# The down projection's first two token groups as seven block products, the third group plain and last

**Profile.** One profiled execution on the slowest core, in us unless ns is written; L12 is line 12 of the kernel. 1 busy time (PEld: TensorE's weight loads), 2 busy tenths in 40 slices (PEclk: granted clock), 3 DMA queues, 4 the chain that ended last, 5 costly groups with the idle time before them and its releaser, 6 DMA issues.

```text
span 2085.4 us, 28974 instructions
## 1 busy us (share of the span) xinstructions
PE 2031.3 (97%) x9990; PEld 1623.2 (78%) x9990; DVE 1307.6 (63%) x1761; ACT 822.4 (39%) x1361; POOL 486.8 (23%) x339
## 2 busy tenths in 40 slices
PE   7999999999989999999999999999999999999996
PEld 6778887655667788788888888888888888887885
DVE  6799834888767855886665566556653543434546
ACT  6222212444467811363443344334433433424223
POOL 4112203666721134111122112211200100102101
PEclk9999999999999999999999999999999999999998
DMA  5151667411089241212211121211156544341103
GB/s 186 66 162 70 203 177 199 81 45 45 18 173 196 67 171 61 91 36 66 70 49 62 65 69 47 65 65 65 45 197 236 186 141 158 129 150 32 41 31 121
DMA packets 83264, 215.79 MB, mean 103 GB/s; under 512 B 26624, under 2 KB 27008, under 8 KB 83200
## 3 DMA queue, kind: packets, MB, share of 16 engines
q1 hardware_dynamic: 82336, 213.85, 33.4%
q10 hardware_dynamic: 864, 1.13, 0.1%
HBM read 156.75 MB, written 58.20 MB: 103 GB/s over the span
## 4 chain that ended last, share of the span: by engine, by line
PE 76%; DVE 9%; issue 7%; ACT 2%; POOL 2%; DMA 2%; SPq 1%; ACTq 0%; POOLq 0%; DVEq 0%
PE ps L326 22%; PE ps L328 22%; PE ps L327 22%; DVE qstd L748 2%; PE ps L1291 2%; POOL key_sum L1147 1%; DVE qt L761 1%; PE ps L1237 1%; DMA raw<-in_w 1%; PE ps L1325 1%; PE ps L1245 1%; DMA KLB<-qkl 1%; PE ps L1301 1%; DVE WL L322 1%; PE ps L1209 1%
## 5 line engine op out<-in xcount | busy, mean ns | idle before, releaser
L326 PE MATMUL ps<-NH,WH 128*128 128x512 f32 x840 | 334.3, 398 | 19.5 <-DVE WL L731 9.6
L327 PE MATMUL ps<-NL,WH 128*128 128x512 f32 x840 | 331.0, 394 | 0.0
L328 PE MATMUL ps<-NH,WL 128*128 128x512 f32 x840 | 330.9, 394 | 0.0
L2477 DVE TENSOR_TENSOR NL<-raw,NH 128x1024 fp32r<-128x1024 f32 x66 | 82.3, 1247 | 197.6 <-ACT NH L2330 197.6
L326 PE MATMUL ps<-NL,NH 128*128 128x512 f32 x528 | 205.9, 390 | 0.2
L326 PEld LDWEIGHTS ps<-NH,WH 128*128 128x128 f32 x840 | 160.2, 191 | 58.3 <-DVE NL L725 10.7
L327 PE MATMUL ps<-NH 128*128 128x512 f32 x528 | 205.5, 389 | 0.0
L328 PE MATMUL ps<-NL 128*128 128x512 f32 x528 | 205.4, 389 | 0.0
L326 PE MATMUL ps<-NH,AH 128*128 128x512 f32 x528 | 205.4, 389 | 0.0
L327 PE MATMUL ps<-NL,AH 128*128 128x512 f32 x528 | 205.4, 389 | 0.0
L328 PE MATMUL ps<-NH,AL 128*128 128x512 f32 x528 | 205.4, 389 | 0.0
(11 more groups left out here) (253 smaller groups left out, 4105.9 us busy)
## 6 DMA issues: line engine op xcount, KB each, us to landing
raw<-in_w SPq DMA_DIRECT2D x102, 512.0 KB, 3.4
A_raw<-in_wu SPq DMA_DIRECT2D x84, 256.0 KB, 2.6
act<-ca SPq DMA_DIRECT2D x22, 768.0 KB, 3.3
NH<-act SPq DMA_DIRECT2D x66, 256.0 KB, 3.4
xst<-in_xT SPq DMA_DIRECT2D x24, 256.0 KB, 3.6
H<-in_xT SPq DMA_DIRECT2D x8, 768.0 KB, 8.9
H<-hT SPq DMA_DIRECT2D x8, 768.0 KB, 6.4
out_yT<-H SPq DMA_DIRECT2D x24, 256.0 KB, 2.1
```

The lines of the kernel that those rows point to most:

```text
L326: nc.tensor.matmul(out, wh, xh, start=first, stop=False, skip_group_check=onto)
L327: nc.tensor.matmul(out, wh, xl, start=False, stop=False, skip_group_check=onto)
L328: return nc.tensor.matmul(out, wl, xh, start=False, stop=last, skip_group_check=onto)
L2477: nc.vector.tensor_tensor(NL[:, 2 * s:2 * s + 2, cols(g)], raw[:, s, :].rearrange("p (a n) -> p a n", a=2), NH[:, 2 * s:2 * s + 2, cols(g) ...
```

**Old kernel.**

| what | before |
|---|---|
| median of 3 runs | 2090.98 us (2089.92 to 2092.71) |
| span of the profiled execution | 2085.4 us |
| TensorE busy (PE) | 2031.3 us, 97% |
| VectorE busy (DVE) | 1307.6 us, 63% |
| ScalarE busy (ACT) | 822.4 us, 39% |
| GpSimd busy (POOL) | 486.8 us, 23% |
| HBM traffic | 156.75 MB read, 58.20 MB written |
| down projection in the trace | first matmul at 1531.80 us, last starts at 1892.66 us |

**Computes.**

```python
D_MODEL, D_FF, PLE_DIM = 1024, 2816, 256
...
    h = h + mixed @ w_out[i]
    n2 = _rmsnorm(h, ffn_norm[i])
    u = _dwconv_centred(n2 @ w_up[i], conv_w[i], conv_b[i])
    a, g = jnp.split(u, 2, axis=-1)
    h = h + (a * jax.nn.gelu(g, approximate=True)) @ w_down[i]
    gate = jax.nn.sigmoid(_rmsnorm(h, ple_norm[i]) @ w_ple_gate[i])
    h = h + gate * (p[i] @ w_ple[i])
return _rmsnorm(h, final_norm)
```

**Modification.** Write the first two groups' inputs as B, split by inner tile (even, odd) and by group (0, 1), and the down weights as W, split by output half (0, 1) and by inner tile (even, odd). The 2 x 2 block product of W and B is then computed with seven block products P1 to P7 instead of eight. Their operands are blocks or sums and differences of blocks: S1 to S4 of weights and T1 to T4 of inputs, which GpSimd forms. The 11 inner pairs are taken in four chunks of 2, 3, 3 and 3; each chunk runs all seven products, each over four banks of 128 outputs, and each product's banks are evicted and added to a running total in SBUF (`z_total`). Two sets of four banks and two sets of split buffers alternate. After the last chunk the third group runs plain, over eight banks as before, and between its tiles VectorE combines the seven totals with the residual into the four output corners, and ScalarE and GpSimd do the squares of groups 0 and 1. The code of the down projection, until now in loops on TensorE, is written out straight. The norm sums of group 0 move to the start of the next stage. The diff, cut to its core:

```diff
+        RA, RB, EX = over("RA", B0, [4, T], F32), over("RB", B0, [4, T], F32, KT * T * 4), over("EX", WH0, [4, T], F32)
+        ZS = [over("ZS0", B0, [4, T], F32R, KT * T * 2), over("ZS1", B0, [4, T], F32R, KT * T * 6)]
+        RS = over("RS", B0, [KT, T], F32)
+        ACC7 = nc.alloc_sbuf_tensor_at("ACC7", [P, KT // 2, GT], F32, offset=X0 + 28 * KB)
...
+        Z_PAIRS = [2, 3, 3, 3]
+        Z_FIRST = [sum(Z_PAIRS[:n]) for n in range(len(Z_PAIRS))]
+        Z_CHUNKS = len(Z_PAIRS)
+        Z_TASKS = ["P1", "P2", "P5", "P6", "P3", "P4", "P7"]
+        NZ = len(Z_TASKS)
+        Z_LAST = Z_CHUNKS * NZ - 1
+        Z11, Z12, Z21, Z22 = range(4)
+        ZS1_, ZT1_, ZS2_, ZT2_ = range(4)
+        Z_WEIGHT = [RA[:, Z11], RA[:, Z12], EX[:, ZS1_], EX[:, ZS2_], RA[:, Z12], RA[:, Z22], RA[:, Z21]]
+        Z_INPUT = [RB[:, Z11], RB[:, Z21], EX[:, ZT1_], EX[:, ZT2_], RB[:, Z22], RB[:, Z21], RB[:, Z12]]
+        FACTORS, ALL_PRODUCTS, COMBOS, QUARTERS = 4 * (NJ - 2), products(LAST_J, X_P3), 4 * HALF, 32 * (NJ - 1)
+        Z_SUMS = ["S1", "T1", "S2", "T2", "S4", "T4", "S3", "T3"]
...
+        def z_total(name, m):
+
+            return {"P1": H[:, HALF + m, cols(1)], "P2": H[:, m, cols(0)], "P3": H[:, m, cols(1)], "P4": H[:, HALF + m, cols(0)],
+                    "P5": H[:, m, cols(2)], "P6": H[:, HALF + m, cols(2)], "P7": ACC7[:, m, :]}[name]
+
+        def z_by_act(idx, m):
+
+            return idx < NZ and m < 3 and Z_TASKS[idx] not in ("P3", "P4")
...
+            def load_act(j):
+                if j < 2:
+                    sp.wait_ge(prod, ALL_PRODUCTS + HALF * Z_LAST)
+                elif j < 4:
+                    sp.wait_ge(w_done, down_tile(j - 2) + 1)
+                else:
+                    sp.wait_ge(d_lo, j - 1)
+                nc.sync.dma_start(NH[:, HALF + j % 2, cols(2)].bitcast(F32), a["act"][j][:, cols(2)]).then_inc(d_ld[j % 2], 16)
...
+            def load_weights_z(n, at):
+                half, odd = divmod(at, 2)
+                k = slice(Z_FIRST[n], Z_FIRST[n] + Z_PAIRS[n])
+                src = w_pairs[odd, k, :, cols(half)].rearrange("q p n -> p q n")
+                nc.sync.dma_start(RA[:, at, 0:Z_PAIRS[n] * GT].rearrange("p (q n) -> p q n", n=GT), src).then_inc((aq_ld[0], aq_ld[1], z_ld[0], z_ld[0])[at], 16)
+
+            def load_input_z(n, at):
+                odd, g = divmod(at, 2)
+                k = slice(Z_FIRST[n], Z_FIRST[n] + Z_PAIRS[n])
+                src = act_pairs[odd, k, :, cols(g)].rearrange("q p n -> p q n")
+                nc.sync.dma_start(RB[:, at, 0:Z_PAIRS[n] * GT].rearrange("p (q n) -> p q n", n=GT), src).then_inc((aq_ld[0], z_ld[1], aq_ld[1], z_ld[1])[at], 16)
...
+            for n in range(1, Z_CHUNKS):
+                if n == Z_CHUNKS - 1:
+                    sp.wait_ge(m_st, 16 * NJ)
+                    nc.sync.dma_start(rstd_h[:], a["pT"][0:P, :]).then_inc(p_ld, 16)
+                elif n == 1:
+                    sp.wait_ge(m_st, 16 * LAST_J)
+                sp.wait_ge(s_sum, z_sum_count(n - 1, "S3"))
+                sp.wait_ge(s_lo, z_lo_count(n - 1, 2, 1))
+                load_weights_z(n, Z11)
+                load_input_z(n, Z11)
+                sp.wait_ge(s_lo, z_lo_count(n - 1, 4, 1))
+                load_weights_z(n, Z12)
+                sp.wait_ge(s_lo, z_lo_count(n - 1, 5, 1))
+                load_input_z(n, Z21)
+                load_weights_z(n, Z22)
+                sp.wait_ge(s_lo, z_lo_count(n - 1, 6, 0))
+                load_weights_z(n, Z21)
+                sp.wait_ge(s_lo, z_lo_count(n - 1, 6, 1))
+                load_input_z(n, Z12)
+                load_input_z(n, Z22)
+            load_down(0)
+            load_down(1)
+            sp.wait_ge(s_lo, z_lo_count(Z_CHUNKS - 1, 6, 1))
+            load_residual(RS[:, LOW, cols(0)], LOW, 0)
+            load_act(0)
+            load_act(1)
+            load_residual(RS[:, TOP, cols(1)], TOP, 1)
+            for j in range(2, NJ):
+                load_down(j)
+                load_act(j)
+                if j in (3, 4):
+                    nc.sync.dma_start(PLE_raw[:, j - 3, :], a["w"][PLE_ROW + j - 3]).then_inc(p_ld, 16)
+                if j == 10:
+                    sp.wait_ge(p_lo, 3)
                     nc.sync.dma_start(rstd_h[:], a["pT"][P:2 * P, :]).then_inc(p_ld, 16)
+                if j == 13:
+                    sp.wait_ge(t_sum, COMBOS + 5 * HALF)
+                    load_residual(H[:, LOW, cols(2)], LOW, 2)
+                    load_residual(H[:, TOP, cols(2)], TOP, 2)
...
+            def factor_sum(n, name):
+                columns = slice(0, Z_PAIRS[n] * GT)
+                w11, w12, w21, w22 = (RA[:, x, columns] for x in range(4))
+                b11, b12, b21, b22 = (RB[:, x, columns] for x in range(4))
+                s1, t1, s2, t2 = (EX[:, x, columns] for x in range(4))
+                out, one, two, op = {"S1": (s1, w21, w22, ALU.add), "S2": (s2, s1, w11, ALU.subtract),
+                                     "S3": (w21, w11, w21, ALU.subtract), "S4": (w12, w12, s2, ALU.subtract),
+                                     "T1": (t1, b12, b11, ALU.subtract), "T2": (t2, b22, t1, ALU.subtract),
+                                     "T3": (b12, b22, b12, ALU.subtract), "T4": (b21, t2, b21, ALU.subtract)}[name]
+                nc.gpsimd.tensor_tensor(out, one, two, op).then_inc(s_sum, 1)
...
+            def factor_product(idx):
+                n, x = z_split(idx)
+                ah, al, bh, bl = z_high(idx, 0), z_low(idx, 0), z_high(idx, 1), z_low(idx, 1)
+                pe.wait_ge(s_lo, FACTORS + 2 * idx + 2)
+                for m in range(HALF):
+                    if idx == 0 and m > 1:
+                        pe.wait_ge(u_copy, copied(LAST_J, (C_A, C_GATE)[m - 2]))
+                    if idx == 1:
+                        if m == 0:
+                            pe.wait_ge(u_copy, copied(LAST_J, C_C11))
+                        else:
+                            pe.wait_ge(combo, combined(LAST_J, (B_C21, B_U3, B_C12)[m - 1]))
+                    if idx > 1:
+                        z_evicted(pe, idx - 2, m)
+                    for p in range(Z_PAIRS[n]):
+                        w, b = slice(P * m, P * m + P), slice(0, GT)
+                        mm = three_pass(z_bank(idx, m), z_part(ah, idx, p, w), z_part(al, idx, p, w), z_part(bh, idx, p, b), z_part(bl, idx, p, b),
+                                        p == 0, p == Z_PAIRS[n] - 1)
+                    mm.then_inc(prod, 1)
+
+            for idx in range(Z_LAST + 1):
+                factor_product(idx)
...
+            def factor_high(idx):
+                n, x = z_split(idx)
+                landed_n = 32 * (n + 1)
+                if idx == 0:
+                    act.wait_ge(prod, products(LAST_J, X_P4))
+                elif idx == 1:
+                    act.wait_ge(prod, products(LAST_J, X_P2))
+                else:
+                    act.wait_ge(prod, ALL_PRODUCTS + HALF * (idx - 1))
+                for side in range(2):
+                    name = Z_TASKS[x]
+                    if name in ("P5", "P6", "P7"):
+                        act.wait_ge(s_sum, z_sum_count(n, "ST"[side] + {"P5": "1", "P6": "2", "P7": "3"}[name]))
+                    elif name == "P3":
+                        act.wait_ge(*((z_ld[1], landed_n) if side else (s_sum, z_sum_count(n, "S4"))))
+                    elif name == "P4":
+                        act.wait_ge(*((s_sum, z_sum_count(n, "T4")) if side else (z_ld[0], landed_n)))
+                    elif side:
+                        act.wait_ge(aq_ld[0 if name == "P1" else 1], QUARTERS + landed_n)
+                    else:
+                        act.wait_ge(aq_ld[0 if name == "P1" else 1], QUARTERS + landed_n)
+                    nc.scalar.activation(z_high(idx, side), z_raw(idx, side), ACT.Copy).then_inc(s_hi, 1)
...
+            def factor_low(idx):
+                for side in range(2):
+                    dve.wait_ge(s_hi, FACTORS + 2 * idx + side + 1)
+                    nc.vector.tensor_tensor(z_low(idx, side), z_raw(idx, side), z_high(idx, side).bitcast(F32), ALU.subtract).then_inc(s_lo, 1)
+
+            def factor_out(idx):
+                name = Z_TASKS[idx % NZ]
+                for m in range(HALF):
+                    if z_by_act(idx, m):
+                        continue
+                    dve.wait_ge(prod, ALL_PRODUCTS + HALF * idx + m + 1)
+                    out = z_total(name, m)
+                    if idx < NZ and name in ("P3", "P4"):
+                        dve.wait_ge(piece_moved[0 if name == "P3" else HALF], 16 * (G + 3))
+                    elif idx >= NZ:
+                        z_evicted(dve, idx - NZ, m)
+                    if idx < NZ and name not in ("P3", "P4"):
+                        nc.vector.tensor_copy(out, z_bank(idx, m)).then_inc(combo, 1)
+                    else:
```

(129 more changed lines are left out.)

206 lines of the change are left out of this document (137 added, 69 removed).

**Effect.** Change in run time: +0.88%.

The changed kernel takes 2109.03 us (median of 5 runs, 2099.43 to 2112.72), against 2089.92 us before on the same chip: a ratio of 1.0088, 95% interval 1.0071 to 1.0106. It is slower by 0.9%, although TensorE does 132 matmuls fewer.

What follows compares the result with a forecast made beforehand. The prediction took the down projection to be bound by TensorE, so only matmuls removed or waits added move the end: 2091.0 - 29.9 + 1.4 + 3 = 2065.5 us; predicted 2065 us, range 2060 to 2073.

Steps and rivals of the forecast that it cites:

- the matmuls removed: Down projection, first two groups: 924 matmuls instead of 1056; 132 fewer at 0.2267 us save 29.9 us, all on the path.
- The step that failed: Down projection: VectorE's 6.5 us per product and GpSimd's sums, added up separately, all fit beside TensorE's 8.2 us per product.
- the first products: Start of the down projection, where convolution taps crowd VectorE: share of 3 us allowed with plain-group entry and end norms.
- The sums' price on GpSimd: Down projection: eight GpSimd sums of 1536 columns take 31 us per chunk of 57 us, off the path.
- The two norms handled together at the end: End of the kernel: share of the 3 us allowed with the first products and the entry to the plain group.
- The late loading of tile 2's input: Plain group: tile 2 loads only when tile 0 has ended, about 6.8 us against 5.4 us of tile 1; 1.4 us lost.
- My strongest case for slower: Down projection: 28 products each wait over 1.3 us for operands, adding 36 us, 2097 us in all; slower had chance 0.03.
- the forecast's own waits: Waits added in the forecast sum: 1.4 us for tile 2, 3 us for first products, plain-group entry and end norms.
- the range that I had given for the change itself: Whole kernel after the change: 2060 to 2073 us, around a forecast of 2065 us.

**Why the prediction was wrong.**

**What held: the matmuls removed.** TensorE issues one 512-column matmul per 0.227 us, and 132 of them are gone, 29.9 us. With GpSimd's block sums cut to 2 of their 1536 columns the down projection shrank from 361.1 to 338.3 us in the trace; the 7.1 us short of the ideal 331.2 are almost all in waits that the trace names (1.1 and 5.3 us).

**The step that failed: durations read where GpSimd was idle were used for a stretch where it is not.** I took 1.9 us per subtraction on VectorE and 1.3 us per 512 columns on GpSimd, added them up separately, found 6.5 us of VectorE's work in a product of 8.2 us, and concluded that all fits. In the changed kernel the two engines take turns there: a VectorE instruction with two SBUF inputs stands until GpSimd's running instruction ends, then runs while GpSimd stands. GpSimd's block sums are 1536 columns long and take 5.0 us each in that alternation, so in the full stretches a VectorE subtraction gets done once per 5.0 us, and a product, which needs two, lasts 9.97 us (from 1614.96 to 1624.93) instead of 8.16.

This is the main cause of the slowdown, by its numbers: with the sums cut to 2 of 1536 columns (two of the seven products then reading plain blocks) and the work of the other engines as it was, the subtractions took 1.76 us instead of 2.4 to 3.9, TensorE's waits for split tiles fell from 22.5 to 1.1 us, and the kernel took 2080.8 us instead of 2109.0: 28.2 of the 43.5 us by which the prediction was off. With all sums kept but done by VectorE, it took 2089.5 us, though VectorE had seemed saturated. With all sums kept on GpSimd but in pieces of 512 columns, 2093.7 us: the wait is for the end of one instruction, so short ones cost less. Work of GpSimd on a buffer that nothing waits for brought back 10.5 us of the 28.2, so the overlap costs even where no sum can come late. The Trainium skill, in "SBUF — State Buffer", section "SBUF: two separate sides", says of VectorE instructions with two SBUF inputs and GpSimd instructions that share a port pair: "whichever ... starts first gets the pair for the whole instruction; the other fully blocks". This case's trace agrees: the subtraction that began at 1619.83 ended at 1624.88, 1.62 us after GpSimd's instruction did; and evictions, which read one operand from PSUM, kept their 0.68 us.

**Where it hit hardest: the first products.** I had allowed 3 us in all for the first products, the entry to the plain group and the norms at the end. The first wait alone was 8.15 us. Between 1536.72 and 1548.86 VectorE had two convolution taps and two splits of 1024 columns ahead of the second product, 4.4 us of work where GpSimd stays away (1.94 + 2 x 1.22 us, with the sums cut to 2 columns); beside GpSimd's sums of 1024 columns, 2.9 to 3.3 us each, they took 12.1 us. The granted clock was 0.70 in the 10 us that hold most of this wait and 0.79 in the next 10, and behind it matmuls came 0.427 us apart for 5 us, the 1.2 GHz level, instead of 0.227.

**The sums' price on GpSimd.** I had 31 us per chunk; one chunk's eight are 3.8 + 4.3 + 6 x 5.0 = 38 us. That they fit into the chunk of 57 us was true and beside the point: ScalarE had to wait for them for only 5.4 us in all, but they were in the way of VectorE. The Trainium skill, "GPSIMD Engine Reference", section "Key points", puts VectorE at about twice GpSimd's rate for elementwise work. The runs agree: 1.76 us against 3.52 us alone for 1536 columns.

**The end was mis-sized too.** The two norms handled together at the end were part of the same 3 us, and the part behind the down projection grew by 14.1 us. Group 2's squares could not be added up until group 0's norm sums had freed the buffer, and the square root for group 0's norm stood behind all eight squares of group 2, so TensorE waited 6.6 us, and the first 20 us behind the down projection had a mean granted clock of 0.74 (before: 1.00). With a buffer of its own for group 2 and the root taken after four squares (the altered end, below), the kernel took 2097.0 us, 12.0 us less, and this part shrank by 11.0 us.

**The plain group** lost 5.3 us in three waits. The late loading of tile 2's input, put down at 1.4 us, cost 0.4 us. The other two, 0.7 and 4.1 us, I had left out: there eight corner sums in a row keep VectorE from the next tile's split. They took 4.9 us before the wait of 0.7 us, and 8.2 us (1823.70 to 1831.89) before the wait of 4.1 us, where GpSimd was adding up squares between them. So by estimate some 3 us of the 4.1 are again the two engines' meeting; no run took those squares off GpSimd to show it.

**The other side was named and priced, not believed.** My strongest case for slower was that each of the 28 products waits over 1.3 us, because GpSimd and VectorE slow each other or because the straight-line code starves TensorE: 2097 us, with a chance of 0.03. The first of its two mechanisms was the right one, the second was not. The price was no measurement: 12 products of the 28 waited for their operands, 22.5 us in all, and one of them 8.15 us. Its sum also left out the 4.4 us of the forecast's own waits; with them it gives 2101.5 us. The account of the trace: 34.3 us lost in the down projection (22.5 + 5.3 us of waits, and 6.5 us that go mostly with the lower clock behind the two long ones) and 14.1 us behind it, against 29.9 us saved; the remaining 3.4 us lie ahead of the down projection, where the work is unchanged. A kernel with the block sums on VectorE, the altered end and the corner sums dealt out over more tiles took 2070.9 us, 0.9899 of before, inside the range that I had given for the change itself.

**What to carry to other kernels.**

An engine's free time is no proof that work put there is free: before moving fp32 sums of two SBUF tensors to GpSimd, count VectorE's instructions with two SBUF inputs in the same stretch, each of which may wait for one whole GpSimd instruction. If both must run, keep GpSimd's instructions short, or let VectorE, which here did the sum in half the time, do it all. A duration is only good for the company in which it was measured, and an engine that reads 100% busy may be standing: giving it more of the work made this kernel 19.5 us faster.

**What the runs showed of the hardware.**

- A VectorE subtraction of 1536 fp32 columns beside GpSimd is shown as busy for 5.05 us, of which, by the ends, it runs about 1.6 us; the profile has no idle time for the rest. The sign of it is in the ends: they lie a constant 1.6 us behind the ends of GpSimd's instructions.
- Taking turns is not one for one everywhere. A GpSimd multiplication of 1024 columns that takes 1.90 us alone was shown as busy for 6.03 us (from 1792.29) in the changed kernel, while VectorE ran four sums of 512 columns with two SBUF inputs in 2.49 us, as fast as alone, and the next tile's split right behind them. There GpSimd stood for several VectorE instructions.
- The same 1536-column subtraction takes 1.76 us alone. The ones that read a GpSimd sum average 2.55 us beside GpSimd pieces of 512 columns and 3.86 us beside 1536-column sums. ScalarE's roundings (1.48 us) and VectorE's evictions from PSUM (0.68 us) don't change.
- The work ahead of the down projection, the same in all nine kernels, took 1530.5 to 1538.4 us in the traces: single executions differ there by as much as some of the effects, so the parts of a span are compared by stage. It also means that of the 18.6 us between the kernel with only the sums on VectorE (2089.5 us) and the one with the altered end and the dealt-out corners as well (2070.9 us), 12.4 us lie in stages that were changed (1.1 + 11.3); of the rest, 3.8 us lie ahead of the down projection.
- TensorE's granted clock fell after waits of 8.15, 6.6 and 4.1 us. Behind 1.5 us waits between full products it stayed at 1.00 in the changed kernel (1600 to 1610 us). Yet with the sums in pieces of 512 columns it had a mean of 0.91 from 1590 to 1610 us, where the only wait was 1.77 us. And the same 3.0 us wait, some 32 us behind the down projection, left the clock at 1.00 in the kernel before and at 0.83 with the end altered. So a wait can cost more than its length, and from these traces I could not say beforehand which will.
